# Rows stored once by token, weight and token scattered to slots, and slots worked out before the first tile's picked rows are turned

### Which function is being tuned?

```python
def hier_moe(h, w_rg, b_rg, w_re, b_re, w1, w3, w2):
    ...
    g_onehot = jax.nn.one_hot(jnp.argmax(g_logits, axis=-1), N_EXPERT_GROUPS, dtype=f32)
    g_w = jnp.sum(g_prob * g_onehot, axis=-1, keepdims=True)
    ...
    top_v, top_i = lax.top_k(e_sel, TOP_K_IN_GROUP)
    top_w = jax.nn.softmax(top_v, axis=-1) * g_w
    ...
    for g in range(N_EXPERT_GROUPS):
        a = jnp.einsum('btd,edf->btef', h, w1[g])
        b = jnp.einsum('btd,edf->btef', h, w3[g])
        hid = jax.nn.silu(a) * b * comb[:, :, g, :, None]
        out = out + jnp.einsum('btef,efd->btd', hid, w2[g])
    return out
```

### What was edited?

The normalised rows are stored once, by token, in a DRAM tensor x_tok without headers. What is scattered to slots is only four values: two weights, four times the token's row number with an offset, and the token. The rows of a tile are gathered by token, with row numbers that VectorE makes from the slot values of that tile, which are loaded (four copies, one for each 32 partitions) one tile ahead. The second tile's row numbers come from small products on TensorE (`second` with `hilo`) instead, and its gathers stand behind five of the ten scatters in GpSimd's order. On VectorE the normalised tiles come ahead of the slot arithmetic, and the slot arithmetic ahead of turning the first tile's picked rows. The gathers for tile n + 1 are now issued in tile n. The results by slot get a tensor of their own, zeroed as before. Left out below: allocations, the constants' columns, and loops peeled for the new indices.

```diff
-    x_rows = nc.dram_tensor("x_rows", [XTILES * TS, ROW], F32, kind="Internal").ap()
-    y_rows = x_rows.rearrange("r c -> (r c)")[0:XTILES * TS * D].rearrange("(r d) -> r d", d=D)
+    x_tok = nc.dram_tensor("x_tok", [NT + 1, D], F32, kind="Internal").ap()
+    x_pieces = x_tok.rearrange("s (r c) -> (s r) c", r=4)
+    slot_rows = nc.dram_tensor("slot_rows", [32 * SLOTS32, 4], F32, kind="Internal").ap()
+    y_rows = nc.dram_tensor("y_rows", [XTILES * TS, D], F32, kind="Internal").ap()
...
+    def slot_source(tile_):
+        return by_slot[:, bass.ds(tile_ * TG, TG), :].rearrange("i w c -> i (w c)")
...
+            for i, tt in enumerate(PICK_ORDER):
+                n = P if tt < TILES else NS
+                sp.wait_ge(*((h2_act, i + 1) if i < 2 else (h2_done, i - 1)))
+                sp.dma_start(x_tok[1 + P * tt:1 + P * tt + n], h2[0:n, tt].rearrange("p r c -> p (r c)"))\
+                    .then_inc(xz_out, 16)
...
+            last_slots = by_slot[:, bass.ds((2 * before_last + 1) * TG, TG), :].rearrange("i w c -> w i c")
+            sp.dma_start(xgl[:, :], last_slots).then_inc(late_in, 16)
...
+            pe.wait_ge(slot_done, 2)
+            for g in range(TG):
+                for tt in range(TILES + 1):
+                    n = P if tt < TILES else NS
+                    for r_ in range(4):
+                        mm = pe.matmul(psum[32 * r_:32 * r_ + 32, 4, 2 * g:2 * g + 2], second[0:n, tt, 32 * g:32 * g + 32],
+                                       hilo[0:n, tt, :], start=(tt == 0), stop=(tt == TILES))
+            mm.then_inc(pos_pe, 1)
...
+            def slots_of(tile_, q):
+                act.dma_start(hd[:, q].rearrange("p g c -> p (g c)"),
+                              slot_source(tile_).unsqueeze(0).to_broadcast([4, 32, TG * 4])).then_inc(hd_in, 16)
+            def tile(jp, q, first=False, more=True, last=False):
+                if more and not (first or last):
+                    act.wait_ge(piece_done, 2 * jp + (q + 2))
+                    slots_of(2 * jp + (q + 3), 1 - q)
                 for g in range(TG):
                     act.wait_ge(a_pe, 8 * jp + (4 * q + g + 6))
                     act.activation(sil[:, g, :], psum[:, g, 0:P], ACT.Silu).then_inc(sil_done, 1)
 
                 if last:
-                    act.wait_ge(weigh_done, 10 * jp + (5 * q + 3))
+                    act.wait_ge(late_in, 144)
                     act.wait_ge(ye_ev, 6 * jp + (3 * q + 3))
-                    act.activation(gw[:, :], tokt[0:TS, 2, :], ACT.Identity, bias=factor[:, 1:2], scale=factor[:, 0:1])\
+                    act.activation(gw[:, :], tokt[0:TS, 2, :], ACT.Identity, bias=xgl[:, 1:2], scale=xgl[:, 0:1])\
                        .then_inc(g_done, 1)
                     return
-                act.wait_ge(weigh_done, 10 * jp + (5 * q + 5))
+                if first:
+                    act.wait_ge(disp_out, 160)
+                    for i in range(2):
+                        slots_of(i, i)
+                    act.wait_ge(piece_done, 2)
+                    for i in range(2):
+                        slots_of(2 + i, i)
...
+                own(dve.tensor_scalar(heads[:, r_, :, 2], token, 4.0, 4.25, ALU.mult, ALU.add))
+                own(dve.tensor_copy(heads[:, r_, :, 3], token))
+            own(dve.tensor_scalar(hilo[:, :, 0], token, cst[:, 7:8], 0.0625, ALU.subtract, ALU.mult))
+            own(dve.tensor_copy(hilo[:, :, 1], cst[:, 5:6].to_broadcast([P, TILES + 1])))
...
+            own(dve.tensor_copy(heads[:, :, 0:TILES, 0], cw[:, :, 0:TILES]))
+            own(dve.tensor_copy(heads[0:NS, :, TILES, 1], cw[0:NS, :, TILES]))
+            normed(0)
...
+            def rows_chosen(out, e):
+                own(dve.scalar_tensor_tensor(lowest[:, e], chosen[:, :, e], -1024.0, before[:, :, e], ALU.mult, ALU.add))
+                dve.tensor_tensor(out[:, :, :], iota[:, :].unsqueeze(1).to_broadcast([P, TILES + 1, TS]),
+                                  lowest[:, e].unsqueeze(2).to_broadcast([P, TILES + 1, TS]), ALU.is_equal)\
+                   .then_inc(slot_done, 1)
+            rows_chosen(first, 0)
+            normed(1)
+            normed(TILES)
...
+            own(dve.tensor_scalar(slotr[:, :, :], sloti[:, :, :], 5, None, ALU.arith_shift_right))
+            own(dve.tensor_scalar(onehot[:, 2, :, 0:2].rearrange("p t r -> p r t"), slotr[:, :, :], 1.0 - 32.0 * SLOTS32, None,
+                                  ALU.mult))
+            dve.scalar_tensor_tensor(slotr[:, :, :], slotf[:, :, :], float(SLOTS32),
+                                     onehot[:, 2, :, 0:2].rearrange("p t r -> p r t"), ALU.mult, ALU.add)\
+               .then_inc(slot_done, 1)
+            for g in range(TG):
+                dve.wait_ge(xgT_pe, g + 1)
+                dve.transpose(xs[:, 0, :, 32 * g:32 * g + 32], channels_of(psum[:, 5 + g, 0:DQ])).then_inc(xs_done, 1)
+            dve.wait_ge(pos_pe, 2)
+            numbers = psum[:, 4, 0:2 * TG].rearrange("p (g n) -> p g n", n=2)
+            own(dve.tensor_scalar(lohi[:, :], numbers[:, :, 1], 4.0, cst[:, 4:5], ALU.mult, ALU.add))
+            dve.scalar_tensor_tensor(piece[:, 1, :], numbers[:, :, 0], 64.0, lohi[:, :], ALU.mult, ALU.add)\
+               .then_inc(piece_done, 1)
...
+                def next_slots():
+                    dve.wait_ge(hd_in, 32 * jp + (16 * q + 48))
+                    dve.tensor_copy(fq[:, nx], hd[:, nx, :, 0:2])
+                    dve.tensor_scalar(piece[:, nx, :], hd[:, nx, :, 2], cst[:, 6:7], None, ALU.add).then_inc(piece_done, 1)
+                def first_slots():
+                    dve.wait_ge(hd_in, 32)
+                    dve.tensor_copy(fq[:, :, :, :], hd[:, :, :, 0:2]).then_inc(piece_done, 1)
...
-            pool.wait_ge(xz_out, 16 * ZERO_N)
-            pool.wait_ge(slot_done, 2)
-            for r_ in range(2):
-                if r_ == 1:
-                    pool.wait_ge(xgT_pe, TG)
-                for i, tt in enumerate(PICK_ORDER):
-                    n = P if tt < TILES else NS
-                    pool.wait_ge(weigh_done, 1)
-                    pool.wait_ge(*((h2_act, i + 1) if i < 2 else (h2_done, i - 1)))
-                    pool.indirect_dma_start(x_rows, bass.IndirectOffsetOnAxis(sloti[0:n, r_, tt:tt + 1], 0),
-                                            h2[0:n, tt].rearrange("p r c -> p (r c)"), None).then_inc(disp_out, 16)
-            pool.wait_ge(disp_out, 160)
             def rows_of(q):
 
                 for g in range(TG):
                     pool.indirect_dma_start(xg[:, q, g, :], None, x_pieces,
                                             bass.IndirectOffsetOnAxis(piece[:, q, g:g + 1], 0)).then_inc(xg_in[q], 16)
 
-            rows_of(1)
-            for r_ in range(4):
-                pool.dma_start(xg[32 * r_:32 * r_ + 32, 0, :, 0:HEAD], x_source(slice(0, TS), r_, slice(0, HEAD)))\
-                    .then_inc(disp_out, 16)
-            pool.wait_ge(disp_out, 224)
+            pool.wait_ge(slot_done, 3)
+            for r_ in range(2):
+                for tt in range(TILES + 1):
+                    n = P if tt < TILES else NS
+                    if r_ == 0 and tt == 0:
+                        pool.wait_ge(xz_out, ZEROED)
+                    pool.indirect_dma_start(slot_rows, bass.IndirectOffsetOnAxis(slotr[0:n, r_, tt:tt + 1], 0),
+                                            heads[0:n, r_, tt, :], None).then_inc(disp_out, 16)
+                if r_ == 0:
+                    pool.wait_ge(xz_out, ZEROED + 16 * (TILES + 1))
+                    pool.wait_ge(xgT_pe, TG)
+                    pool.wait_ge(piece_done, 1)
+                    rows_of(1)
             pool.wait_ge(tab_done, 3)
             pairs = pool.value_load(tab[0:1, TABLE:TABLE + 1], min_val=NE // 2, max_val=MAX_PAIRS)
             before_last = pool.value_load(tab[0:1, TABLE + 1:TABLE + 2], min_val=NE // 2 - 1, max_val=MAX_PAIRS - 1)
-            with pool.Fori(0, before_last) as jp:
+            def next_rows(jp, q):
+                pool.wait_ge(piece_done, 2 * jp + (q + 2))
+                pool.sem_inc(zrow_done, 1)
+                rows_of(1 - q)
+            next_rows(0, 1)
+            with pool.Fori(1, before_last) as jp:
                 for q in range(2):
-                    pool.wait_ge(weigh_done, 10 * jp + (5 * q + 6))
-                    pool.sem_inc(zrow_done, 1)
-                    rows_of(q)
+                    next_rows(jp, q)
+            next_rows(before_last, 0)
```

More of the change, by code:

```diff
@@ L50 @@
 ZROW = XTILES * TS - 1
-HEAD = 8
-QROW = HEAD + DQ
-ROW = 4 * QROW
+SLOTS32 = TG * (XTILES + 1)
 TABLE = 32
@@ L223, in _build @@
     assert sample_end <= toks_at
[L224 removed]
+    zrow = Region(top - 2048 - 64)("zrow", [P, D // 2])
     ybHi = Region(toks_at)("ybHi", [P, KC, NT], F32R)
@@ L265, in _build @@
     r = Region(h2_at)
-    h2 = r("h2", [P, TILES + 1, 4, QROW])
+    h2 = r("h2", [P, TILES + 1, 4, DQ])
     lg_at = r.at
@@ L298, in _build @@
     assert r.at <= h2T_at + KC * NT * 4
```

(76 more changed lines are left out.)

28 lines of the change are left out of this document (8 added, 20 removed).

### What does the profiler show before the change?

The page is one execution under the profiler, slowest core; times in us unless marked ns, Lnnn a source line. Parts: engine busy times, 40 slices in busy tenths (PEclk is TensorE's granted clock), DMA queues, the critical chain, the costliest instruction groups (busy, mean ns, idle before and its releaser), DMA issues. The chain is left out here.

```text
span 1175.0 us, 28928 instructions
## 1 busy us (share of the span) xinstructions
PE 1103.4 (94%) x12044; PEld 909.0 (77%) x12044; DVE 558.8 (48%) x1273; ACT 364.2 (31%) x659; POOL 226.4 (19%) x329
## 2 busy tenths in 40 slices
PE   3898999999999999999989999999988999999975
PEld 2798989999999898988759999998934555555532
DVE  1744655565655655453254344354573333333326
ACT  5422333332333333232125445432320222221112
POOL 0343444444442200000000000000024211111021
PEclk9999999999999999999998999999988999999996
DMA  9999988878956689656888888649669999999986
GB/s 304 364 364 375 335 287 303 283 256 278 324 173 205 222 312 347 236 180 216 331 298 293 297 274 291 205 117 305 249 252 337 403 424 423 424 422 424 422 302 163
DMA packets 167375, 353.11 MB, mean 301 GB/s; under 512 B 13676, under 2 KB 118300, under 8 KB 152751
## 3 DMA queue, kind: packets, MB, share of 16 engines
q1 hardware_dynamic: 151406, 322.99, 74.7%
q0 software_dynamic: 8736, 20.85, 5.5%
q10 hardware_dynamic: 7152, 8.13, 2.3%
HBM read 322.15 MB, written 117.86 MB: 374 GB/s over the span
## 5 line engine op out<-in xcount | busy, mean ns | idle before, releaser
L916 PE MATMUL psum<-hHi,whi 128*128 128x272 f32 x1216 | 359.5, 296 | 3.2 <-DVE hLo L1644 2.4
L916 PE MATMUL psum<-hLo,whi 128*128 128x272 f32 x1216 | 351.9, 289 | 0.0
L916 PE MATMUL psum<-hHi,wlo 128*128 128x272 f32 x1216 | 350.4, 288 | 0.0
L916 PEld LDWEIGHTS psum<-hHi,whi 128*128 128x128 f32 x1216 | 229.8, 189 | 15.6 <-issue 9.9
L916 PEld LDWEIGHTS psum<-hHi,wlo 128*128 128x128 f32 x1216 | 230.0, 189 | 0.0
L916 PEld LDWEIGHTS psum<-hLo,whi 128*128 128x128 f32 x1216 | 229.2, 188 | 0.0
L1260 PE MATMUL psum<-e,xs 128*32 128x256 f32 x3072 | 174.0, 387 | 6.0 <-DVE xs L2177 5.3
L1596 DVE TENSOR_TENSOR wlo<-wraw,whi 128x1024 fp32r<-128x1024 f32 x100 | 132.6, 1329 | 79.9 <-ACT whi L1361 79.3
L1260 PEld LDWEIGHTS psum<-e,xs 128*32 128x32 f32 x3072 | 94.8, 112 | 83.2 <-issue 6.5
L1361 ACT ACTIVATE whi<-wraw 128x1024 fp32r<-128x1024 f32 x100 | 104.8, 1052 | 32.3 <-PE psum L916 20.6
L1271 PE MATMUL psum<-e,hT 128*32 128x256 f32 x1440 | 80.3, 379 | 0.0
(11 more groups left out here) (359 smaller groups left out, 1681.9 us busy)
## 6 DMA issues: line engine op xcount, KB each, us to landing
e<-in_w_dram SPq DMA_DIRECT2D x96, 1024.0 KB, 14.8
wraw<-in_w_in_dram SPq DMA_DIRECT2D x76, 512.0 KB, 5.8
out_dram<-in_cache_k_dram SPq DMA_DIRECT2D x32, 1022.0 KB, 9.2
out_dram<-in_cache_v_dram SPq DMA_DIRECT2D x32, 1022.0 KB, 7.9
adar<-in_w_ada_dram SPq DMA_DIRECT2D x36, 512.0 KB, 6.9
kvr<-in_cache_k_dram SPq DMA_DIRECT2D x8, 2048.0 KB, 9.3
kvr<-in_cache_v_dram SPq DMA_DIRECT2D x8, 2048.0 KB, 7.8
x_rows<-zrow SPq DMA_DIRECT2D x7, 1188.0 KB, 12.0
```

Of the source, the lines that this page charges most:

```text
L916: mm = pe.matmul(psum[:, t, 0:HALF], w[:, slot, k, :], x[:, k, cols], start=(k == 0 and n == 0), stop=(k == k_n - 1 and n == 2))
```

### How fast was the old version?

| what | value |
|---|---|
| time, median of 3 runs | 1179.28 us (1175.07 to 1181.54) |
| profiled execution, its own time | 1176.88 us |
| its span | 1175.0 us |
| TensorE busy in the span | 1103.4 us (94%) |
| granted TensorE clock, mean; 870 to 880; 890 to 901; 950 to 1116 us | 0.976; 0.63; 0.95; 1.00 of full |
| DMA engines' busy share, 860 to 870; 880 to 890; 890 to 901; 950 to 1116 us | 0.38; 0.90; 1.01; 1.02 |
| slot numbers written by VectorE (L2090) | at 869.8 us |
| last store of a tile's results issued; first gather of the final sum | 1124.5 us; 1134.7 us |

### What happened to the run time?

The edit cost 1.3% of the run time.

The change makes the kernel slower: 1193.15 us median of 10 runs (1183.65 to 1203.55) against 1177.03 us (1170.67 to 1184.67, 10 runs) before, ratio 1.013 with a 95% interval of 1.0089 to 1.017. The profiled execution is one of the milder ones: 1182.63 us, span 1180.8 us.

The account below looks back on a forecast made before the run. TensorE alone was to set the pace (10.36 plus 5.18 us per tile), transfers nearly as full. Of 9 us gained at the second tile, some 5 were to remain after the third tile's giving back: 1174.0 us, range 1165 to 1183.

Parts of the forecast that it names:

- The front: From routing to second tile: first tile given 3 us, second starting near 892 instead of 901.35, some 9 us sooner.
- The giving back at the third tile: Before the third tile: row numbers pass a chain, rows turned at 911 to 917, a new gap of about 4 us.
- the sum for the later tiles: Loop, rows fetched one tile ahead: numbers 2, issue 4, landing 6.5, turning 1.7, about 14 of 15.54 us; just fits.
- My way to the other side: Loop: landings over 8 us, each of 13 tiles waits about a microsecond, ending near 1187 us; chance of slower 0.19.
- The clock's part: Tile after a TensorE gap: a gap seems to cost clock, 13.22 us instead of 10.36, 2.9 us.

### Why was the prediction wrong?

I forecast 1174.0 us and faster; the kernel takes 1193.15 us against 1177.03, ratio 1.013.

**The main cause** is the slot load that the change puts into every tile, a load of 6 KB with the weights and row numbers of a tile's slots. On ScalarE's queue six of the loop's loads took 18.2 to 21.2 us, and VectorE's wait gives a load one tile of 15.54 us, since both buffers are counted on one semaphore and the wait asks for the load issued in the tile before too. Late slots make late row numbers, late gathers and late turned rows, and TensorE stands 1.8 to 2.6 us ahead of six of the loop's twelve tiles, and behind four of these stops it runs at a lower clock: third to fifteenth tile took 209.45 us instead of 186.60. With all slots loaded once, ahead of the loop, that stretch took 186.5 us and the kernel 1176.17 us (ratio to before 0.9989); with the load issued from GpSimd's queue, where it lands in 6.0 us, 1176.54 us (0.9996). Both also free ScalarE of a wait for row numbers that stands ahead of its silu; that this wait is not the cause is shown by the kernel with the load split in four, which keeps it and has no stop in these twelve tiles.

**The front was right.** I said that the first tile would start 3 us sooner and the second some 9 us; measured from the counting of the experts, which the change leaves alone, they start 3.7 and 10.0 us sooner.

**The giving back at the third tile was mis-sized.** I forecast that 4 us of the 9 would go there: rows turned 20 to 26 us after the last scatter's landing near 891, from transfers of 3 to 6 us each. The chain took 25.4 us, the long end of that: the last scatter landed in 5.76 us, but the first slot loads took 9.00 us, and behind them stand the first tile's weighting, two more loads and then VectorE's row numbers, with all of ScalarE's and VectorE's work on the second tile queued behind. And it began 4.7 us later than I had put it: the last scatter landed at 890.4, which is 895.7 on the clock of the trace before, whose counting came 5.25 us later. TensorE stood 11.50 us in the second tile, and the third started 0.4 us later than before, counted from the same point. All of the front's gain was gone there. This is also why the variants without stops in the loop only reach the time of before. Leaving out the five scatters of the second choice in the kernel with one slot load brought the third tile 3.7 us forward and the time to 1169.57 us (0.9945, against 0.9989 with them, with intervals that overlap): in the traces the sooner start lasts to the end where it survives the second tile.

**The step that failed** is the sum for the later tiles, "numbers at 2 us into the tile, issue 4, landing 6.5, turning 1.7, about 14 of 15.54 us". Issue, landing and turning held: the gathers landed in 6.3 us. The numbers did not: in the six tiles with a wait for slots they were made 8 to 9 us into the tile, which makes that sum 20 to 21 us. I took for granted that a load issued tiles ahead is there, and neither priced it nor read what the wait's constant counts. VectorE waited 6.6 to 8.2 us for slots, six times in the loop. My way to the other side (gathers that land in over 8 us, 1187 us) was near in time by luck: the gathers are as fast as before, and one tile ahead in the variants that lose nothing, too.

**The clock's part** was seen rightly in kind: a gap costs clock. I priced it at 2.9 us, 13.22 us against 10.36, which are of two views; in the timeline alone it is 13.22 against 10.53, 2.7 us behind a gap of 5.30. Behind gaps of 2.4 to 2.6 us the first products took 12.25 us instead of 10.55, 1.7 us each in four tiles, so 6.8 of the 22.9 us, with a granted clock of 0.86 from 964 to 976; behind the two gaps of 1.81 us they took 10.57, and nothing was lost. The chip granted 0.66 of full clock in the 11 us in which TensorE stood in the second tile, and 0.97 over the loop where it had 1.00 before. TensorE's idle times in the loop's timeline add up to 14.4 us.

**The end gave some back.** With TensorE slower, the weight loads caught up (8.8 us to landing instead of 14.8). The stretch from the fifteenth tile took 56.6 us instead of 68.8: the last result store landed in 2.91 us instead of 9.45, which is 6.5 of the 12.2 us. For the rest no run gives a cause; the granted clock behind the first gather of the final sum was 0.94 there and 0.76 before. The profiled execution lost only 5.8 us of span, 5.25 us of help from ahead of the change included; the median loses 16 us. No trace shows one of the slower executions, so how their loss divides is not known.

**Why the load is slow** is shown by the packet records of the trace, which have queue, size, start and time of each piece that was moved. A load of the change issued at 933.17, right behind four result stores on the same queue, moved its first piece at 944.42, when these stores were through, and then its 128 pieces of 48 bytes one at a time until 953.58. I first held that the stores alone were it, and gave that up when a kernel with the load issued ahead of them still took 18.3 us a load and 1187.67 us (1.0094); but there the stores of the tile before were still in the queue, so that kernel doesn't rule them out. Written as four transfers of 32 partitions instead of one transfer of four copies, with the same 128 pieces in the same queue and place, each landed in 12.8 us and the kernel took 1180.39 us (1.0029, interval 0.9998 to 1.006): the wait for the first piece stays near 11 us, but up to three pieces move at once and all are through in 3.3 us instead of 9.2.

The Trainium skill, page "DMA: Bandwidth & Descriptors", section "Rules for kernel authors", says that an outermost dimension of fewer than 16, such as a leading repetition of c copies, confines a transfer to at most c DMA engines. The fall from 9.2 to 3.3 us agrees with it; no run here counts engines. An estimate from the trace fits too: a weight piece of 8 KB took 309 ns, and if each engine moves one of them between two slot pieces, 32 pieces on each of four engines take 9.9 us and 8 on each of sixteen 2.5 us.

The same page, in the section "Why a DMA increments its semaphore by 16 and not by 1", states this choice for GpSimd's queue too, with an exception for some direct copies. There this form landed in 6.0 us, so the trace shows no slow load: it records four pieces of 1,536 bytes instead of 128 of 48, and no result stores stand on that queue. Whether the larger pieces or the queue without stores matters more, no run separates.

Counting the two buffers apart, which grants a load two tiles, brought 1183.3 us (1.005), not all: with two loads in flight they landed 18.8 to 19.1 us apart, up to 36.90 us after their issue, so ScalarE's queue needs longer than a tile's 15.54 us for one tile's transfers, whatever the wait counts. The Trainium skill, page "DMA: Bandwidth & Descriptors", section "Why a DMA increments its semaphore by 16 and not by 1", asks for one semaphore for each buffer in flight, so that the count is sure; what that does for the time is shown here alone. With it the loop's first stop moved from 962 to about 1040 us.

### What carries over to other kernels?

A load of a few bytes in a loop is not free because it is small or issued early: write down which issue the wait's count really asks for, and compare the landing with that distance under full queues, not with the number of buffers. Compare also the time that the queue needs for all transfers of one round (18.8 us here) with the round (15.54 us): more buffers only put off a queue that is too slow. Load small per-tile values once for all tiles where they fit, and on a queue as full as ScalarE's here do not let a short repetition be the slowest dimension of a transfer of small pieces. A gain at the front is worth its size at the first point where everything must meet; look for that point before adding it up.

### What did the runs show that I had not expected?

- A load of 6 KB took 18.2 to 21.2 us on ScalarE's queue six times in the loop, more than the 9.2 us of a 96 KB store on the same queue (in the kernel with one slot load), and 6.0 us on GpSimd's. The packet records hold it as 128 pieces of 48 bytes on the one queue and as four of 1,536 bytes on the other.
- The same large slot load took 9.35 us when issued at 895.9 and 15.10 us when issued at 885.6, in kernels that differ by the second choice's scatters.
- A loop that loses 22.9 us shows up as 5.8 us in the profiled span, because the end took 12.2 us less and the start differs by up to 5.6 us between executions.
